# Layer 1's last conditioning group at the end of layer 0's experts, with squares summed by the stage ahead

## What was changed

It has five parts that are joined by the buffers they use.

1. Group 5 of the conditioning leaves `latent_mixer`. `ab_up` fetches 13 units and multiplies 11, with one turn, copy and bias fewer. At the end of `moe0` SP fetches units 40 to 47 behind the last weight piece into ring places whose pieces are used up, each behind its phase (151, 151, 159, 159, 160, 160, 163 and 164 of 164). PE multiplies and turns them ahead of the first turn of the mix, ACT copies ahead of the first scaling of the mix, DVE adds the bias ahead of mix(0).
2. `out_stage` (`ab_out`, `na_out`) squares each finished chunk of x on ACT and adds the squares on DVE while the products run (`Tally`); PE sums over features at the end and ACT writes the root to a corner of `P.h`. The products have 6 banks (`ab_out`) or 7 (`na_out`) in place of 8.
3. The mixes at the end of `moe0` and `moe1` do so tile by tile: ACT squares a finished tile, PE sums it (`tally_tile`) two turns later, the last two sums and the root stand behind the last add. A latent tile falls into one 32-row group, a context tile into two. `ffn0`, `mod1`, `ffn1` and the final norm begin with the reciprocal (`rooted`, `made`).
4. `EarlyLogits`: POOL folds gain and shift into the routing weights, PE computes logits from x itself inside `ffn0` and `ffn1`, DVE scales them by the reciprocal root, and an offset made of the shift is added with the bias. The experts' block begins with the turns of the logits.
5. The first visits' rows are made on PE by a matmul of each row tile with the one-hot table (`first_rows`, 8 x 6 matmuls in fp32 in layer 0, 8 x 4 in layer 1) in place of the gather over DRAM. For that ACT writes rows in another order of features. The slot table stands behind the first wide. SP waits for these rows ahead of the 16th piece.

```diff
+LATE_GROUP = 5
...
-            ada.place("later", spare, range(2 * DC, ada.GROUPS * DC))
+            ada.place("later", spare, range(2 * DC, LATE_GROUP * DC))
...
-                              beside=Beside(ada, range(21, 42), {2 * n: (18 + n,) for n in range(19)}, {12: (2,), 28: (3,)}))
+                              beside=Beside(ada, range(21, 34), {3 * n: (18 + n,) for n in range(11)}, {19: (2,)}))
...
+class Tally:
...
+    def square(self, act, j):
+        if j == 0:
+            self.nc.scalar.activation(self.P.root_table[:], self.P.eps[:, 0:1], ACT.Sqrt).then_inc(self.table_loaded, 1)
+        if j >= 3:
+            act.wait_ge(self.added, j - 2)
+        out = self.squares[j % 2] if j else self.sums
+        self.nc.scalar.activation(out[:], self.P.x[:, j, self.all], ACT.Square).then_inc(self.squared, 1)
...
+    def tensor(self, pe):
+        pe.wait_ge(self.added, DC - 2)
+        for quads, total, cols in zip(self.quads, self.total, self.cols):
+            quads.add(total[:, 0:quads.m], self.P.ones[:, 0:QUAD], self.sums[:, cols], True, False)
+        pe.wait_ge(self.squared, DC)
+        for quads, total, cols in zip(self.quads, self.total, self.cols):
+            last = quads.add(total[:, 0:quads.m], self.P.ones[:, 0:QUAD], self.squares[(DC - 1) % 2][:, cols], False, True)
+        last.then_inc(self.summed, 1)
...
+class EarlyLogits:
...
+    def fold(self, pool):
+        P, w_route = self.P, self.inputs.w_route
+        pool.wait_ge(self.inputs.w_in, 2 * 16)
+        for w in self.which:
+            for out, by in ((self.gained, P.scale[:, self.l, 1, :, w]), (self.shifted, P.mod[:, self.l, 3 * DC:4 * DC, w])):
+                self.nc.gpsimd.tensor_tensor(out[:, w], w_route[:], by.unsqueeze(2).to_broadcast([PART, DC, self.W]), ALU.mult).then_inc(self.folded, 1)
...
+    def shift(self, pe):
+        pe.wait_ge(self.copied, 2 * len(self.which))
+        for w in self.which:
+            for c in range(DC):
+                last = self.nc.tensor.matmul(self.offsets[:, w, :], self.P.ones[:], self.shifted[:, w, c, :], start=c == 0, stop=c == DC - 1)
+        last.then_inc(self.offset_ready, 1)
...
                     if n == plan.OWN + 2:
+                        sp.wait_ge(feats_ready, 1)
...
+                for u, n in zip(now, late_slots):
+                    sp.wait_ge(used, plan.freed[last_in[n]])
+                    ada.fetch(sp, u)
                 sp.wait_ge(used, 4 * N)
...
+                def first_rows():
+                    pe.wait_ge(rows_act, NT)
+                    pe.wait_ge(first_made, 1)
+                    for c in range(DC):
+                        for t in range(NT):
+                            by_chunk = row_places[t].rearrange("t (c p) -> t c p", c=DC)
+                            hot = first_hot[:, t * FIXED:(t + 1) * FIXED, :].rearrange("p e n -> p (e n)")
+                            last = nc.tensor.matmul(feats_ps[:, c, :], by_chunk[:, c, :], hot, start=t == 0, stop=t == NT - 1)
+                    last.then_inc(feats_ready, 1)
...
-                pe.wait_ge(rows_act, NT)
-                rows(0)
-                slot_table()
+                first_rows()
                 for s in range(N):
+                    if s == 1:
+                        slot_table()
...
+                for u in late_units[0:DC]:
+                    ada.multiply(pe, u)
+                if ada is not None:
+                    ada.turn(pe, LATE_GROUP)
+
+                def tally_tile(t):
+                    pe.wait_ge(mix_squared, t + 1)
+                    for c in range(DC):
+                        for q, a, m, at in quads_of[t]:
+                            last = nc.tensor.matmul(result_ps[0][q * QUAD:(q + 1) * QUAD, at:at + m], P.ones[:, 0:QUAD], squares[t % 2][:, c, a:a + m],
+                                                    start=c == 0, stop=c == DC - 1)
+                    last.then_inc(mix_summed, 1)
...
+                    if t >= 2:
+                        tally_tile(t - 2)
...
+                tally_tile(NT - 2)
+                tally_tile(NT - 1)
...
+                if ada is not None:
+                    ada.bias(dve, LATE_GROUP)
                 mix(0)
```

More of the change, by code:

```diff
@@ L551, in halves, with norm_stage @@
 def halves(x):
     return x.rearrange("p (h m) -> p h m", h=2)
-def norm_stage(nc, P, tag, jobs, eps, center=False, ahead=None, beside=None, group=None, squares_in=None, slab=None):
+def norm_stage(nc, P, tag, jobs, eps, center=False, ahead=None, beside=None, group=None, squares_in=None, slab=None, logits=None, rooted=False):
     C, n_tok = DC, sum(j.n for j in jobs)
@@ L589, in _ @@
                     beside.sync(sp)
-        if slab is not None:
+        if slab is not None or logits is not None:
             @block.gpsimd
             def _(pool):
-                slab.pool(pool)
+                if slab is not None:
+                    slab.pool(pool)
+                if logits is not None:
+                    logits.fold(pool)
         @block.scalar
@@ L611, in _ @@
                     for c, dst in enumerate(j.dst):
+                        if logits is not None and n == len(jobs) - 1 and c == C - 2:
+                            logits.copy(act, jobs)
                         act.wait_ge(scaled, n * C + c + 1)
@@ L642, in _ @@
                 quads[n].spread(by_half[n], P.pick, root[:, cols[n]], root_spread)
+            if logits is not None:
+                for c in range(C):
+                    logits.multiply(pe, c, jobs)
+                logits.shift(pe)
             if group is not None:
@@ L715, in tensor @@
             last = self.quads.add(self.total, self.P.ones[:, 0:QUAD], self.squares[c], c == 0, c == DC - 1)
-        last.then_inc(self.summed, 1)
+        if not self.made:
+            last.then_inc(self.summed, 1)
         pe.wait_ge(self.inverted, 1)
@@ L1059, in _ @@
                     p.take("dve", result(n), link).then_inc(taken["dve"], 1)
+                if tally is not None and (n + 1) % tally.per_row == 0:
+                    tally.add(dve, n // tally.per_row)
                 if beside is not None:
@@ L1074, in _ @@
                 nc.scalar.activation(x_hi[:, c, :], x[:, c, :], ACT.Copy).then_inc(x_rounded, 1)
+            if tally is not None:
+                for j in range(DC):
+                    act.wait_ge(taken["dve"], (j + 1) * tally.per_row)
+                    tally.square(act, j)
+                tally.root(act)
             if "act" in engines:
@@ L2147, in _ @@
                         sp.sem_inc(x_done, 1)
+                for u in then:
+                    ada.fetch(sp, u)
             @block.gpsimd
```

276 lines of the change are left out of this document (191 added, 85 removed).

## What the kernel has to compute

```python
def rmsnorm(x, g):
    xf = x.astype(jnp.float32)
    y = xf * lax.rsqrt(jnp.mean(xf * xf, axis=-1, keepdims=True) + RMS_EPS)
    return (y * g.astype(jnp.float32)).astype(x.dtype)

def modulate(x, g, shift, scale):
    return rmsnorm(x, g) * (1 + scale) + shift
...
    for l in range(DEPTH):
        mod_l = (silu_c @ w_ada[l] + b_ada[l])[:, None, :]
        sh1, sc1, g1, sh2, sc2, g2 = jnp.split(mod_l, 6, axis=-1)
        h_l = modulate(x_lat, norm_mix[l], sh1, sc1)
        # mixer_ab in layer 0, mixer_na in layer 1
        x_lat = x_lat + g1 * o_l
        h_l = modulate(x_lat, norm_ffn[l], sh2, sc2)
        # hier_moe: logits from h, top group, top 2 of its 8 experts
        x_lat = x_lat + g2 * y
    return rmsnorm(x_lat, norm_final)
```

## The kernel as it stood

| | us |
|---|---|
| median of 3 runs | 3599.15 |
| lowest and highest | 3592.58, 3599.3 |
| the profiled execution | 3606.98 |
| its span in the trace | 3605.1 |

### Its profile

The page is one execution under the profiler, slowest core; times in us unless marked ns, Lnnn a source line. Parts: engine busy times, 40 slices in busy tenths (PEclk is TensorE's granted clock), DMA queues, the critical chain, the costliest instruction groups (busy, mean ns, idle before and its releaser), DMA issues. The chain is left out here.

```text
span 3605.1 us, 48930 instructions
## 1 busy us (share of the span) xinstructions
PE 3134.4 (87%) x19227; PEld 2150.2 (60%) x19227; DVE 1453.9 (40%) x2502; ACT 761.6 (21%) x1477; POOL 269.1 (7%) x471
## 2 busy tenths in 40 slices
PE   6999998798887599786987567988999999899998
PEld 5734677333333498663333336866888778678886
DVE  4225564300000533663000006455565574555555
ACT  3013571211111301631111111142110111221101
POOL 0000040111111200001111111000000000000000
PEclk8999999799998699897999878999999998999998
DMA  7176822999999424619999984212333175023321
GB/s 251 55 294 178 204 21 61 363 389 391 403 398 412 142 72 67 74 52 385 393 405 406 407 348 144 78 42 79 96 93 112 41 101 75 24 82 102 105 91 53
DMA packets 349969, 675.08 MB, mean 187 GB/s; under 512 B 68275, under 2 KB 275220, under 8 KB 294359
## 3 DMA queue, kind: packets, MB, share of 16 engines
q1 hardware_dynamic: 334396, 635.41, 52.8%
q0 software_dynamic: 13312, 31.49, 2.6%
q10 hardware_dynamic: 2067, 5.48, 0.4%
HBM read 639.00 MB, written 45.09 MB: 190 GB/s over the span
## 5 line engine op out<-in xcount | busy, mean ns | idle before, releaser
L3735 ACT ACTIVATE ffn_mixed<-ffn_mixed 128x512 f32<-128x512 f32 x44 | 27.8, 632 | 394.1 <-DVE ffn_mixed L3656 394.1
L1972 PE MATMUL moe0b_wide_ps<-moe_raw,moe0b_feats 128*64 128x512 f32 x208 | 98.2, 623 | 14.5 <-DMA moe_raw<-in_moe_w_up 14.5
L1987 DVE TENSOR_TENSOR moe0b_hidden<-moe0b_hidden,moe0b_wide_ps 64x512 f32<-64x512 f32 (+1 forms) x21 | 12.7, 603 | 239.1 <-ACT moe0b_hidden L1984 239.1
L1987 DVE TENSOR_TENSOR moe1b_hidden<-moe1b_hidden,moe1b_wide_ps 64x512 f32<-64x512 f32 (+1 forms) x18 | 10.3, 573 | 234.7 <-ACT moe1b_hidden L1984 234.7
L1987 DVE TENSOR_TENSOR moe0b_second<-moe0b_second,moe0b_wide_ps 64x512 f32<-64x512 f32 (+1 forms) x20 | 12.2, 611 | 227.6 <-ACT moe0b_second L1984 227.6
L1987 DVE TENSOR_TENSOR moe1b_second<-moe1b_second,moe1b_wide_ps 64x512 f32<-64x512 f32 (+1 forms) x18 | 10.3, 573 | 220.8 <-ACT moe1b_second L1984 220.8
L1973 PE MATMUL moe0b_wide_ps<-moe_raw,moe0b_feats 128*64 128x512 f32 x208 | 98.5, 624 | 0.0
L3653 DVE TENSOR_SCALAR ffn_mixed<-ffn_gate_ps,all_cols 128x512 f32<-128x512 f32 x44 | 35.6, 810 | 145.7 <-PE ffn_up_ps L3585 141.1
L1496 DVE TENSOR_REDUCE attn_top<-attn_scores 128x1 f32<-128x768 f32 (+1 forms) x96 | 72.4, 776 | 38.0 <-PE attn_scores L1409 38.0
L243 POOL CAST second_first_hi<-all_ahead 128x1024 fp32r<-128x1024 f32 x8 | 9.7, 1218 | 997.0 <-DMA all_ahead<-in_ffn_w_up 711.2
L1465 ACT ACTIVATE attn_probs_t<-attn_turned 128x512 f32<-128x512 f32 x112 | 63.4, 604 | 82.4 <-PE attn_turned L1423 82.4
(11 more groups left out here) (998 smaller groups left out, 8829.3 us busy)
## 6 DMA issues: line engine op xcount, KB each, us to landing
moe_raw<-in_moe_w_gate SPq DMA_DIRECT2D x88, 1024.0 KB, 28.5
moe_raw<-in_moe_w_up SPq DMA_DIRECT2D x88, 1024.0 KB, 28.9
moe_raw<-in_moe_w_down SPq DMA_DIRECT2D x86, 1024.0 KB, 29.1
all_ahead<-in_ffn_w_up SPq DMA_DIRECT2D x88, 512.0 KB, 5.1
all_h<-in_moe_w_gate SPq DMA_DIRECT2D x26, 1024.0 KB, 28.3
all_h<-in_w_ada SPq DMA_DIRECT2D x23, 1024.0 KB, 6.6
all_h<-in_moe_w_down SPq DMA_DIRECT2D x21, 1024.0 KB, 30.4
ffn_down<-in_ffn_w_down SPq DMA_DIRECT2D x40, 512.0 KB, 3.6
```

The lines of the kernel that those rows point to most:

```text
L1972: nc.tensor.matmul(wide_ps[n][LOW, :], x[:, c, :], gate[:, at], start=c == 0, stop=c == DC - 1)
L1987: return nc.vector.tensor_tensor(hidden[n][HIGH, 0:cols], hidden[n][HIGH, 0:cols], wide_ps[n][HIGH, 0:cols], ALU.mult)
```

## Timing with the edit

The edit hardly moved the run time (+0.15%).

The changed kernel takes 3601.72 us (median of 20 runs, 3592.02 to 3608.64), the kernel before 3597.03 in as many runs beside it: a ratio of 1.0015, with a 95% interval of 1.0008 to 1.0022, so 3 to 8 us slower. At 0.15% that is within the 0.2% that the prediction called no change. The forecast was 3600.0. The profiled execution of the changed kernel has a span of 3602.0 us at a mean granted clock of 0.940.

The account below looks back on a forecast made before the run. PE was taken to bound ab_up, DMA the expert stages once under way, DVE's additions the mix. Terms -8.5 + 10 + 4.5 - 2 - 5.5 - 3.6 + 6 = +0.9 on 3599.15 gave 3600 us, range 3585 to 3615.

Parts of the forecast that it names:

- 1, ab_up: Layer 0's up-projection: the conditioning group leaves, eight units and a turn fewer on a full PE, -8.5 us.
- 2, the group at the mix: Layer 0's mix: the group's slices share DMA with the picks, land near 1206, and delay the first add, +10 us.
- Rival A: Layer 0's mix: slices served ahead of picks or landing in the gap, sum -11, 3588 us; chance 0.31 with milder forms.
- 3, squares in layer 0's mix: Squares and sums end behind the last add, +4.5 us; mod1 loses its squares, sums and root, -2.
- Rival B: Both mixes: PE stays at 1.2 GHz and becomes the bound, +15 in all, 3614 us; chance 0.17.
- 4, layer 0's front: Ahead of layer 0's experts: earlier logits and first rows by matmul keep DMA from running dry, -5.5 us.
- Rival C: Front of the experts: slow first rows or dear copies and fold, DMA still runs dry, +8, 3608 us; chance 0.09.
- 5, layer 1's front: Ahead of layer 1's experts: the same gain as in layer 0 with four tiles, -4.1 - 1.2 + 1.7 = -3.6 us.
- 6, layer 1's mix: Last adds move by 1 to 2, three sums, a square and a root follow, +6 us; final norm 0.

Follow-up runs that it names:

- group_back: Changed kernel with group 5 of the conditioning back beside ab_up and rope: 3600.86 us, ratio to the kernel before 1.0016.
- after_skip: Changed kernel with one test ahead of the loop over up to 23 extra visits on PE, ACT and DVE: 3599.37 us, ratio to before 1.0013.
- few_bytes_skip: after_skip with only an eighth of each of the group's slices fetched, all columns still multiplied: 3585.86 us, ratio to before 0.9973.
- late_join: Changed kernel with the group's matmuls behind the mix's turns 1 to 4, copy, turn and bias behind the last add: 3595.07 us, ratio 1.0001.

## Review

### Why the prediction was right, step by step

The forecast, that gains at PE-bound and DMA-bound places are paid back in the two mixes, held: 3601.72 against 3600.0, and by the stages +0.9 where the sum said +0.9. That both agree so closely is luck. The forecast added 0.9 to a median of three runs, 3599.15; against the 3597.03 of twenty runs the change cost 4.7. And of the six steps none was nearer than 1.3 us: against what they gave, they were off by 1.4, 4.1, 2.1, 1.3, 3.9 and 3.2, four one way and two the other, and these cancel to nothing. The mechanisms of most steps did hold.

- **1, ab_up, -8.5:** -9.9. PE is full in both kernels, and group_back has 86.5 again, so what ab_up lost is the group's; the term was short by 1.4, which no run takes apart.
- **2, the group at the mix, +10:** +11.6 to the first add, and 2.5 more in the pace of the tiles, which the step had left out ("later tiles keep their 3.27"): the first two mixes now come at once, and the seventh pick, issued when the first of them is done (1190.79), keeps ACT waiting to 1198.06. The mechanism of the +10 is the one named. The last slice was put at 1206 - 1184.5 = 21.5 us after the last down-projection; after_skip shows 22.3, with slices further apart once picks run beside them, and few_bytes_skip shows that without the transfer nothing is left. What the step did not see is PE's loop of 17.25 us: in the kernel before 16.56 us of issue stood ahead of PE's first turn, the prediction has no word on them, and PE alone would have come nearly as late as the slices. Rival A, slices served first and joined at 1198, 13.5 us behind, falls with after_skip's 22.3. The Trainium skill ("DMA: Bandwidth & Descriptors", "Queues, rings and completion order") says that each DMA engine takes turns between the queues that hold work. The runs agree: slices went from some 2.5 to 3.7 us apart when the picks came, and picks were 8 us later even without a join (late_join).
- **3, squares in layer 0's mix, +4.5 and mod1 -2:** +3.5 and -3.1. The sums at the end were 5.55 us for three tiles, 0.12 a pass, close to the 2.0 us a tile assumed, at the high clock (1.00 in the row below). Rival B needed over 0.17; only the first latent tile's sum in layer 1 reached it, with 2.78 us for 16 passes.

```profile
1209.10:1214.65 5.55, 5.42 (x49) 4.88 (x48) 2.48 (x10) 2.11 (x2) 0.00 (x0) 1.00 0.00 0
```

- **4, layer 0's front, -5.5:** +1.1 and -7.9. DMA never ran dry. The first rows took 12.7 us, starting at 635.66 (13 to 23 were the bounds), and the first expert matmul came 42.3 us after the first weight, where it had been 57.9. Rival C falls for layer 0.
- **5, layer 1's front, -3.6:** +2.9 and -2.6, so +0.3. Its sign was wrong. SP's first weight came 2.9 later, not 1.7. And the idle time did go, 12.5 to 8.4 us over the stage when summed in stretches of 5 us, but DMA's busy time rose from 532.8 to 534.3 instead of falling by the gathered 0.5 MB: the first gathers used to land in the gap and now run beside full weight transfers. That this is what the 1.5 us are is argued from the sums alone; no run took it apart.
- **6, layer 1's mix, +6:** +4.0 in the mix's stages and -1.2 behind: the last adds moved by 0.5, and no more than one sum stood in their way. The end was put too late.

The clock was less of a risk than the bounds made it, here at least. In the changed kernel PE came out of its 17 us pause at 1.2 GHz and ran the rest of the group at 2.4, by the granted clock of the two stretches (0.50 and 1.00):

```profile
1178.50:1182.20 3.70, 3.65 (x20) 1.12 (x24) 0.00 (x0) 0.00 (x0) 0.00 (x0) 0.50 0.82 333
1182.20:1187.50 5.30, 5.23 (x48) 1.33 (x40) 0.00 (x0) 0.00 (x0) 0.00 (x0) 1.00 0.31 120
```

The first two slices took 3.64 us, the other six 0.92 each. In after_skip, with a pause ahead of each slice, seven of the eight took 1.7 to 1.9.

### What to carry to other kernels

A gap in DMA's share ahead of a gather was not free time for another transfer: what was still in flight when the gather started took its share from it, here 8 of 11 us. Count the bytes that don't fit into the gap, and ask who waits for what comes behind. Work that is moved ahead of a block's end delays the next block's first DMA, here by 1.6 and 1.8 us; where DMA set the stage, a shorter chain behind that point won nothing, and the two parts that let DMA start early and never run dry (logits from raw x, rows without DRAM) won alone, with one test ahead of the empty loops, 0.3% where the whole change lost 0.15%.

### What was not expected

A loop over 23 visits that never happen takes at least 15.5 of the 17.25 us that PE stands in the changed kernel, about 0.7 us an empty turn, and 9.9 of ACT's 10.44 (after_skip). In the kernel before PE stands 16.56 us at the same loop. The profile calls it issue, which reads like nothing; a row with that releaser and many microseconds deserves a look at the code between. The Trainium skill ("Advanced Engine Details and Errata", "Control Flow Timing") gives about 0.11 us for a compare-and-branch. A turn measured here costs several times that, and no run shows what it is made of. One test ahead of the loop took PE's wait to 1.73 us, ended by DMA. It was worth 1.6 us in the kernel before, where most of it lay beside the picks' landing.
